# The second mixer's queries: VectorE instead of ScalarE makes the two scaled copies out of the PSUM bank

## The chip, the cores and the metric

The kernel runs on one core of a Trainium2 chip. The metric is the device time of one execution in microseconds (us); smaller is better. Names of engines: PE is TensorE (PEld its weight loads), DVE is VectorE, ACT is ScalarE, POOL is GpSimd, and SP is the queue that issues the weight loads from memory. A bank is one of the eight PSUM banks, 128 partitions by 512 float32.

## What is computed

The program is a whole network of two blocks on a sequence of 256 tokens and width 1024, all in float32. The stage touched here is the mixer of the last layer: queries, keys and values per head of 64, root-mean-square norms of each query and key head, windowed attention with a sink for 12 heads and attention over a memory for 4 heads. Cut to that:

```python
# l = 1, the second mixer
kv   = rmsnorm_2(h, kv_norm) @ w_kv
k    = rmsnorm_2(kv[..., :256].reshape(B, S, 4, 64), k_norm);  v = kv[..., 256:]
proj = rmsnorm_2(h, norm_mix[1]) @ w_in[1]                     # 1024 columns, 16 heads
main, mq = proj[..., :768], proj[..., 768:]
q    = rmsnorm_2(main.reshape(B, S, 12, 64), q_norm[0])        # mean of squares by head, times a gain
main_out = swa_sink_attention(q, k, v, sinks[0])               # scores - slope*distance, window 128, sink
mqh  = rmsnorm_2(mq.reshape(B, S, 4, 64), mem_q_norm[1])
mem_out  = memory_attention(mqh, mk, mv)
h = h + concat([main_out, mem_out]) @ w_out[1]
h = h + (relu(rmsnorm_2(h, norm_mlp[1]) @ w_up[1]) ** 2) @ w_down[1]
```

## The kernel before

Every weight matrix comes as a stream of half chunks of 128 x 2048 float32. For each half chunk ACT rounds the weights to a high part (`high_parts`, L639), and DVE takes the rest as a low part (`low_parts`, L1624, the line of `low_parts` in the profile); PE multiplies high by high, low by high and high by low. PE needs the low part only after the first 8 matmuls of a half chunk. There are 3 slots of high parts and 2 of low parts, and each engine is an ordered list written by hand: an instruction that waits holds up everything behind it on its engine. SP loads a half chunk into one of 3 raw slots, after DVE has made the low part of the one that lay there.

The queries of the second mixer are the product `inb`: four half chunks, named ("inb", 0) to ("inb", 3), each of which leaves one PSUM bank with 256 query features of 256 tokens (two tiles of 128 features, that is four heads). The first three hold the windowed heads, the last one the memory heads. From each bank ACT makes three things in `take_queries`: the squares (L998), and two scaled copies (L1001), one of the upper 64 partitions and one of the lower 64, into the two halves of `q_swa`; the other half of each stays zero, so that a matmul over 128 partitions gives one head's scores. The scale is the gain of the norm over 8, in `small`, made by DVE (L2219, L2220). PE takes the mean of the squares by head (`query_means_b`, L1510), ACT the root (`query_roots`, L1007), DVE the inverse (`take_inverses`, L2150 and L2151). Roots scale the slope tiles on POOL (L613), inverses go into the exponentials.

Then `attention("swa", ...)` runs on all engines over 12 heads ("units"), two scores ahead. For unit u: scores on PE (L1281), row maxima on DVE (`maxima`, L1724 and L1736), exponentials on ACT (L711, L720), row sums and the scaling of the probabilities on DVE (`normalise`, L1773 to L1777), the turn of them on PE (`turn`, L1318), a copy of that on ACT (`turned`, L735) and the product with the values on PE (L1295), whose result DVE takes out (L1791, L1792). The fourth half chunk of `inb` is multiplied after the scores of the first two units (`last_half` on PE, `last_queries` on ACT). DVE's list has at the first unit, as filling, `take_inverses(2)`, which begins with the low part of the next weights ("outb").

The semaphores that the text names: `head_sq` counts the squares of ACT, `half_done` the half chunks that PE is through with, `lin_free` the emptied banks (`empty_lin` signals, `lin_emptied` waits).

Of the kernel before, what the change touches and what calls it, by code (L numbers as in the profile page):

```python
# [12 lines left out]
ALU = mybir.AluOpType  # L13
ACT = mybir.ActivationFunctionType
AX = mybir.AxisListType

P = 128
# [6 lines left out]
HD = 64  # L24
# [7 lines left out]
SWA_HEADS = 12  # L32
SWA_TILES = SWA_HEADS * HD // P
# [174 lines left out]
def build(nc, x_in, mem_in, mem2_in, wstream, experts, vecs_in, bc_in, final_g, rel_in, keys_in, pool_in,  # L208
          consts_in, onehot_in, cnt_in, scratch, out):
    LIN, LAST, MISC, EARLY = plan()  # L210
    ctx = ExitStack()
    with ctx:
        def sb(name, shape, dt=F32):
            return ctx.enter_context(nc.sbuf_tensor(name, shape, dt))
# [3 lines left out]
        def sem(name):  # L218
            sems[name] = ctx.enter_context(nc.semaphore(name))
            return sems[name]  # L220
# [22 lines left out]
        def part(at, *shape):  # L243
            n = int(np.prod(shape))
            v = arena[:, at:at + n]
            if len(shape) == 2:
                v = v.rearrange("p (a b) -> p a b", a=shape[0])
            if len(shape) == 3:
                v = v.rearrange("p (a b c) -> p a b c", a=shape[0], b=shape[1])
            if len(shape) == 4:  # L250
                v = v.rearrange("p (a b c d) -> p a b c d", a=shape[0], b=shape[1], c=shape[2])
            return v
# [38 lines left out]
        sq2 = part(11520, KC, S)  # L291
        raw2 = part(13568, KC, S)
        q_swa = part(0, 2, KC, S)
        k_swa = part(4096, 2, S)
        sqk = part(13568, 4, S)
        v_swa = part(5632, TB, 2, 2, P)
        alibi = part(5120, TB, S)
        slopes = part(14592, SWA_HEADS, TB, P)
# [35 lines left out]
        small = sb("small", [P, 16])  # L334
# [36 lines left out]
        memory_roots = sem("memory_roots")  # L371
        swa_out = sem("swa_out")
        v_zeros = sem("v_zeros")
        query_gains = sem("query_gains")
        out_s = sem("out_s")
        dve_chain = sem("dve_chain")
        act_chain = sem("act_chain")
# [11 lines left out]
        head_sq = sem("head_sq")  # L389
# [35 lines left out]
        def lin_bank(key):  # L425
            return banks[LIN[key] % 4]
# [13 lines left out]
        def empty_lin(ins, key):  # L440
            ins.then_inc(lin_free[LIN[key] % 4], 1)
# [4 lines left out]
        def lin_emptied(eng, key):  # L446
            eng.wait_ge(lin_free[LIN[key] % 4], LIN[key] // 4 + 1)

        def misc_emptied(eng, key):
            eng.wait_ge(misc_free[MISC[key] % 4], MISC[key] // 4 + 1)  # L450

        def gain(name):
            a, n = VEC[name]
            return vecs[:, a:a + n]
# [168 lines left out]
        def _(act):  # L623
# [160 lines left out]
            for j in range(4):  # L784
                product(("q", j))
                src = lin_bank(("q", j)).rearrange("p (a b) -> p a b", a=2)
# [84 lines left out]
            for l in range(2):  # L871
                key = ("mkr", "ab"[l])
# [121 lines left out]
            def take_queries(key, t, dst, gain_):  # L994

                product(key)
                src = lin_bank(key).rearrange("p (a b) -> p a b", a=2)
                act.activation(sq2[:, t, :], src, ACT.Square).then_inc(head_sq, 1)  # L998
                for c in range(2):
                    lo, hi = c * HD, (c + 1) * HD  # L1000
                    e = act.activation(dst[lo:hi, c], src[lo:hi], ACT.Copy, scale=gain_[lo:hi])  # L1001
                empty_lin(e, key)
# [36 lines left out]
            act.activation(sqk[:, 0:2, :], k_swa[:, :, :], ACT.Square).then_inc(head_sq, 1)  # L1039
            roots(("kr",), sqk[:, 2:4, :])  # L1040
            def queries(j):
                g = 10 if 2 * j < SWA_TILES else 11
                t = slice(2 * j, 2 * j + 2)
                take_queries(("inb", j), t, q_swa[:, :, t, :], small[:, g:g + 1])

            def last_queries():

# [7 lines left out]
                empty_misc(act.activation(query_root[:, 3, :], misc_bank(key)[:, 0:8], ACT.Identity,  # L1055
                                          bias=small[:, 9:10]), key)

            act.wait_ge(query_gains, 1)
            queries(0)
            queries(1)  # L1060
            query_roots(("qr", 0), 0)
# [10 lines left out]
        def _(pe):  # L1072
# [275 lines left out]
            b = fill_misc(("bias",))  # L1348
# [19 lines left out]
            b = fill_misc(("subm",))  # L1368
# [6 lines left out]
            for j in range(4):  # L1375
                b = fill_misc(("sub", j))
# [11 lines left out]
            for name, buf in (("u", 0), ("o", 1)):  # L1388
                features(buf, **split_made(name))
                for l in range(2):  # L1390
                    if buf == 0:
                        pe.wait_ge(head_sq, l + 1)
                        b = fill_misc(("mkr", "ab"[l]))
# [170 lines left out]
            b = fill_misc(("kr",))  # L1564
# [19 lines left out]
            def memory_scores(h, qb):  # L1584

                if h == 0 and qb == 0:
                    misc_emptied(pe, ("qr", 3))
                return [(q_swa[:, h % 2, SWA_TILES + h // 2, qb * P:(qb + 1) * P], memk[:, 1, h // 2, :])]

            attention("swa", SWA_HEADS, 1, 2,  # L1590
                      lambda u, qb: [(q_swa[:, u % 2, u // 2, qb * P:(qb + 1) * P], k_swa[:, u // 6, :]),
                                     (slopes[:, u, qb, :], alibi[:, qb, :])],
                      lambda u: [lambda kb: v_swa[:, kb, u // 6, u % 2, :]],
                      [None, None, lambda: query_means_b(3)], last_half, after=("memb", memory_scores))
            attention("memb", MEM_HEADS, 1, 2, memory_scores,
# [6 lines left out]
        def _(dve):  # L1602
            def do(ins):

                chain(dve, ins, dve_chain)
# [11 lines left out]
            def low_parts(upto):  # L1617

                for n in range(halves[0], min(upto, NHALF)):
                    dve.wait_ge(hi_ready, n + 1)  # L1620

                    if n >= LO:
                        dve.wait_ge(half_done, n - LO + 1)
                    dve.tensor_tensor(w_lo[:, n % LO, :, :], raw[:, n % RAW, :, :],  # L1624
                                      w_hi[:, n % HI, :, :].bitcast(F32), ALU.subtract).then_inc(lo_ready, 1)
                halves[0] = max(halves[0], upto)

            def product(key):

                low_parts(LAST[key] + 1)  # L1630
                wait_lin(dve, key)

            def rows2(ap):
                return ap.rearrange("p (a b) -> p a b", a=2)
# [286 lines left out]
            for j in range(4):  # L1921
                key = ("cout", j)
                product(key)
                g = gate_c[:, 2 * j:2 * j + 2, :]
# [10 lines left out]
            for j in range(4):  # L1935
                key = ("aout", j)
                product(key)
                g = gate_a[:, 2 * j:2 * j + 2, :]
# [4 lines left out]
                hi, lo = op_hi[:, 0, 2 * j:2 * j + 2, :], op_lo[:, 0, 2 * j:2 * j + 2, :]  # L1943
# [145 lines left out]
            for j in range(4):  # L2089
                ins = low_block(0, j)  # L2090
# [71 lines left out]
            def half_tile(t0):  # L2162

                def f(h):
                    lo = HD * (h % 2)
                    return lo, lo + HD, 1, t0 + h // 2, S
                return f
# [18 lines left out]
            def mlp(l):  # L2186
# [14 lines left out]
                for g in range(4):  # L2201
# [4 lines left out]
                    if g:  # L2206
# [10 lines left out]
            do(dve.memset(v_swa[:, :, :, 0, HD:P], 0.0))  # L2217
            dve.memset(v_swa[:, :, :, 1, 0:HD], 0.0).then_inc(v_zeros, 1)
            do(dve.tensor_scalar(small[:, 10:11], gain("qn"), HD ** -0.5, None, ALU.mult))  # L2219
            dve.tensor_scalar(small[:, 11:12], gain("mqnb"), HD ** -0.5, None, ALU.mult).then_inc(query_gains, 1)  # L2220
            do(dve.tensor_scalar(neg_sink, bc[:, 4 * HD:4 * HD + SWA_HEADS], -1.0, None, ALU.mult))
            low_parts(LAST[("kvb", 1)] + 2)
            misc_emptied(dve, ("kr",))
            do(dve.reciprocal(sqk[:, 2:4, :], sqk[:, 2:4, :]))
            at_point(dve.scalar_tensor_tensor(k_swa[:, :, :], k_swa[:, :, :], gain("kn"), sqk[:, 2:4, :], ALU.mult,
                                              ALU.mult), "k_swa")

            def take_inverses(j):
                low_parts(LAST[("inb", j)] + 2)
                query_inverses(("qr", j), j)  # L2230
# [5 lines left out]
            def memory_inverses():  # L2236
# [2 lines left out]
                dve.wait_ge(memory_roots, 1)  # L2239
                do(dve.tensor_scalar(query_neg[:, 3, :], query_inv[:, 3, :], -1.0, None, ALU.mult))  # L2240

            take_inverses(0)
            take_inverses(1)
            attention("swa", SWA_HEADS, 1, 2, swa_extra, half_tile(0),
                      [lambda: take_inverses(2), None, None, memory_inverses], after="memb")
            attention("memb", MEM_HEADS, 1, 2, lambda u: {}, half_tile(SWA_TILES), begun=True)
            mlp("b")

# [97 lines left out]
```

## Time and profile before

| what | us |
|---|---|
| median of 3 runs | 1714.71 (1712.36 to 1716.21) |
| the profiled execution, its own time | 1712.17 |
| its span in the profile | 1710.3 |
| PE busy | 1507.9 (88%) |
| DVE busy | 1099.8 (64%) |
| ACT busy | 757.0 (44%) |
| stage of this change | about 1430 to 1505 |

All positions below are us from the start of the span of the profiled execution, whose own time is 1.9 us more than the span. An engine's busy time is summed over its instructions; neighbouring instructions overlap a little, so that starts, not durations, tell how far apart two of them lie. A row of a timeline with "x2" merges two instructions, and its duration is that of both.

### The profile page before, as it was taken

How to read it: one execution, taken by the hardware profiler on the slowest of the kernel's cores; microseconds unless marked ns; L12 is line 12 of the kernel's file. 1: busy time of each engine (PE TensorE's matmuls, PEld its weight loads, DVE VectorE, ACT ScalarE, POOL GpSimd, SP SyncE). 2: the span in 40 equal slices, each digit the busy share in tenths (PEclk: the TensorE clock that was granted, in tenths of full speed). 3: DMA queues.
4: the chain of work that ended last, by engine and by line, in shares of the span. 5: the costliest groups of instructions: out<-in, count | busy, mean ns of one | idle time of the engine just before them, and what ended most of it. 6: DMA issues, size and time to landing. Idle time of an engine off the chain costs nothing.

```text
span 1710.3 us, 19980 instructions
## 1 busy us (share of the span) xinstructions
PE 1507.9 (88%) x7512; PEld 1116.0 (65%) x7512; DVE 1099.8 (64%) x2001; ACT 757.0 (44%) x1394; POOL 274.8 (16%) x317
## 2 busy tenths in 40 slices
PE   7999999999997877777777777778999999899999
PEld 7999989988983322232222222237788888778887
DVE  5459646765586666666666677457576556757654
ACT  5544555444443333333343343335455336755532
POOL 0000000000024333333333333312000001100000
PEclk9999999999999999999999999999999999999999
DMA  6744444453489999999999999963255553126553
GB/s 235 257 173 173 148 148 148 172 173 124 166 317 420 421 421 422 421 422 421 422 420 422 420 400 422 416 269 110 99 201 194 196 195 126 57 82 214 180 192 121
DMA packets 71040, 442.06 MB, mean 258 GB/s; under 512 B 7031, under 2 KB 9343, under 8 KB 25504
## 3 DMA queue, kind: packets, MB, share of 16 engines
q0 software_dynamic: 36864, 268.45, 37.9%
q1 hardware_dynamic: 30208, 163.59, 27.8%
q10 hardware_dynamic: 3872, 8.75, 1.5%
q8 instruction: 59, 0.97, 0.2%
q14 instruction: 37, 0.30, 0.0%
HBM read 439.70 MB, written 2.63 MB: 259 GB/s over the span
## 4 chain that ended last, share of the span: by engine, by line
PE 62%; DMA 24%; DVE 8%; ACT 3%; issue 2%; POOL 0%; ACTq 0%; SPq 0%; DVEq 0%; POOLq 0%
DMA arena<-experts,xn 24%; PE banks L1126 18%; PE banks L1155 18%; PE banks L1473 8%; PE banks L1186 7%; PE banks L1191 4%; DVE arena L2030 2%; DVE w_lo L1624 1%; PE banks L1281 1%; PE banks L1233 1%; PE banks L1304 1%; ACT xn L924 1%; ACT xn L928 1%; ACT xn L917 1%; PE banks L1318 1%
## 5 line engine op out<-in xcount | busy, mean ns | idle before, releaser
L1473 PE MATMUL banks<-arena,xn 128*128 128x512 f32 x1024 | 482.6, 617 | 158.4 <-ACT xn L928 158.4
L1624 DVE TENSOR_TENSOR w_lo<-raw,w_hi 128x2048 fp32r<-128x2048 f32 x154 | 352.5, 2290 | 221.7 <-PE banks L1155 102.5
L1473 PEld LDWEIGHTS banks<-arena,xn 128*128 128x128 f32 x1024 | 189.6, 194 | 449.4 <-ACT xn L928 255.7
L2030 DVE CUSTOM_DVE_ANT_0 arena<-arena,banks 128x1024 f32<-128x1024 f32 x256 | 312.3, 1220 | 213.6 <-DMA arena<-experts,xn 213.5
L639 ACT ACTIVATE w_hi<-raw 128x2048 fp32r<-128x2048 f32 x154 | 294.9, 1916 | 205.9 <-PE banks L1155 124.9
L574 POOL DMA_INDIRECT arena<-experts,xn x256 | 243.1, 950 | 433.8 <-PE banks L1473 383.9
L1126 PE MATMUL banks<-op,w_hi 128*128 128x256 f32 x2016 | 273.5, 285 | 2.3 <-ACT op L664 2.3
L1126 PEld LDWEIGHTS banks<-op,w_hi 128*128 128x128 f32 x2016 | 254.4, 192 | 6.8 <-ACT op L664 3.6
L1155 PE MATMUL banks<-w_hi,op 128*128 128x512 f32 x896 | 226.0, 392 | 0.0
L917 ACT ACTIVATE xn<-xn,stat 128x2 f32<-128x2 f32 x128 | 37.8, 295 | 395.0 <-DVE xn L2030 395.0
L1155 PEld LDWEIGHTS banks<-w_hi,op 128*128 128x128 f32 x896 | 168.3, 189 | 34.8 <-issue 0.3
L1126 PE MATMUL banks<-op,w_lo 128*128 128x256 f32 x1008 | 142.5, 284 | 2.4 <-DVE w_lo L1624 2.3
L1126 PEld LDWEIGHTS banks<-op,w_lo 128*128 128x128 f32 x1008 | 130.1, 192 | 3.2 <-DVE w_lo L1624 3.2
L561 POOL TENSOR_TENSOR stat<-stat,small 128x2 f32<-128x2 f32 (+1 forms) x12 | 7.9, 657 | 748.0 <-DVE stat L1642 725.5
L1186 PE MATMUL banks<-op,w_hi 128*128 128x512 f32 x496 | 124.6, 393 | 0.0
L1155 PE MATMUL banks<-w_lo,op 128*128 128x512 f32 x448 | 120.6, 391 | 0.0
L1186 PEld LDWEIGHTS banks<-op,w_hi 128*128 128x128 f32 x496 | 89.1, 189 | 15.7
L1155 PEld LDWEIGHTS banks<-w_lo,op 128*128 128x128 f32 x448 | 84.5, 189 | 17.7
L928 ACT ACTIVATE xn<-consts,xn 128x128 f32<-128x128 f32 x256 | 88.8, 394 | 4.2
L1191 PEld LDWEIGHTS banks<-op,w_lo 128*128 128x128 f32 x512 | 70.1, 190 | 5.0
L1191 PE MATMUL banks<-op,w_lo 128*128 128x256 f32 x512 | 72.1, 282 | 0.0
L924 ACT ACTIVATE xn<-xn 128x1 f32<-128x1 f32 x256 | 61.4, 287 | 4.2
(237 smaller groups left out, 1190.5 us busy)
## 6 DMA issues: line engine op xcount, KB each, us to landing
raw<-wstream SPq DMA_DIRECT2D x154, 1024.0 KB, 5.1
arena<-experts,xn POOLq DMA_INDIRECT x256, 13.1
xn<-mem_in ACTq DMA_DIRECT2D x2, 1024.0 KB, 5.1
scratch<-scratch ACTq DMA_DIRECT2D x1, 1536.0 KB
x<-x_in SPq DMA_DIRECT2D x2, 512.0 KB, 4.9
arena<-scratch ACTq DMA_DIRECT2D x1, 1024.0 KB, 7.4
arena<-keys_in ACTq DMA_DIRECT2D x1, 1024.0 KB, 5.0
out_dram<-x SPq DMA_DIRECT2D x4, 256.0 KB, 2.0
```

The costliest lines, as they stand in the source:

```text
L574: pool.indirect_dma_start(rows[:, k % GSLOTS, :], None, experts, bass.IndirectOffsetOnAxis(ap=expert[:, k // PAIRS, at:at + 1], axis=0))\
L639: act.activation(w_hi[:, n % HI, :, :], raw[:, n % RAW, :, :], ACT.Copy).then_inc(hi_ready, 1)
L917: act.activation(gact[:, s:s + 2], dots[:, s:s + 2], ACT.Gelu, scale=stats("ffn")[3][:, k // PAIRS:k // PAIRS + 1]).then_inc(gelu_ready, 1)
L924: act.activation(wact[:, s + e:s + e + 1], gact[:, s + e:s + e + 1], ACT.Copy, scale=weight[:, k // PAIRS, at:at + 1]).then_inc(wact_ready, 1)
L928: act.activation(diag[:, s + e, :], ident, ACT.Copy, scale=wact[:, s + e:s + e + 1])\
L1126: mm = pe.matmul(lin_bank(key)[:, tokens_], l, m, start=start, stop=stop, skip_group_check=bool(amid) or not (first and last))
L1155: mm = pe.matmul(lin_bank(key), a[:, src, k0 + kc, tb * P:(tb + 1) * P], w[:, :, kc, :], start=start, stop=stop, skip_group_check=True)
L1186: pe.matmul(b, hi[:, kc, f], op[:, :, src, kc, :], start=(kc == 0), stop=False, skip_group_check=True)
L1191: mm = pe.matmul(high, lo[:, kc, f], op_hi[:, src, kc, :], start=False, stop=(kc == KC - 1), skip_group_check=True)
L1473: mm = pe.matmul(sums[:, n, :], diag[:, s, :], rows[:, s, D + n * CW:D + (n + 1) * CW], start=(at == 0), stop=(at == PAIRS - 1), skip_grou ...
L1624: dve.tensor_tensor(w_lo[:, n % LO, :, :], raw[:, n % RAW, :, :], w_hi[:, n % HI, :, :].bitcast(F32), ALU.subtract).then_inc(lo_ready, 1)
L2030: dve.tensor_tensor_reduce(u, u, token_rows[k // PAIRS][:, :, :], 1.0, 0.0, ALU.mult, ALU.add, dots[:, s:s + 1]).then_inc(dot_ready, 1)
```

## The change

The squares stay on ACT. The two scaled copies of each `inb` bank move to DVE, which waits for ACT's squares of that bank, makes both copies and signals the bank as empty. PE now waits, at units 0, 4 and 8 and at the first memory head, for the emptied bank of the queries that it is to read. The wait of ACT on the gains (`query_gains`) goes, since DVE makes the gains itself.

```diff
@@ ACT
             def queries(j):
-                g = 10 if 2 * j < SWA_TILES else 11
-                t = slice(2 * j, 2 * j + 2)
-                take_queries(("inb", j), t, q_swa[:, :, t, :], small[:, g:g + 1])
+                key = ("inb", j)
+                product(key)
+                act.activation(sq2[:, 2 * j:2 * j + 2, :], lin_bank(key).rearrange("p (a b) -> p a b", a=2), ACT.Square)\
+                   .then_inc(head_sq, 1)
...
-            act.wait_ge(query_gains, 1)
             queries(0)
@@ PE
             def memory_scores(h, qb):
 
                 if h == 0 and qb == 0:
+                    lin_emptied(pe, ("inb", 3))
                     misc_emptied(pe, ("qr", 3))
...
+            def window_scores(u, qb):
+
+                if u % 4 == 0 and qb == 0:
+                    lin_emptied(pe, ("inb", u // 4))
+                return [(q_swa[:, u % 2, u // 2, qb * P:(qb + 1) * P], k_swa[:, u // 6, :]),
+                        (slopes[:, u, qb, :], alibi[:, qb, :])]
@@ DVE
+            def take_queries(j):
+
+                key = ("inb", j)
+                low_parts(LAST[key] + 1)
+                g = 10 if 2 * j < SWA_TILES else 11
+                src = rows2(lin_bank(key))
+                dve.wait_ge(head_sq, 5 + j)
+                for c in range(2):
+                    lo, hi = c * HD, (c + 1) * HD
+                    ins = dve.tensor_scalar(q_swa[lo:hi, c, 2 * j:2 * j + 2, :], src[lo:hi], small[lo:hi, g:g + 1],
+                                            None, ALU.mult)
+                empty_lin(ins, key)
...
+            take_queries(0)
+            take_queries(1)
             take_inverses(0)
+            take_queries(2)
             take_inverses(1)
+
+            def last_queries():
+
+                take_queries(3)
+                take_inverses(2)
+
             attention("swa", SWA_HEADS, 1, 2, swa_extra, half_tile(0),
-                      [lambda: take_inverses(2), None, None, memory_inverses], after="memb")
+                      [last_queries, None, None, memory_inverses], after="memb")
```

DVE's list of before from the last low part ahead of the first unit's maxima to the inverses of the second half chunk (L2150 and L2151 are the inverses, L1724 and L1736 the maxima of units 0 and 1, the first of them named in the last row):

```order
L1624 TENSOR_TENSOR w_lo<-raw,w_hi 128x2048
L2150 RECIPROCAL arena<-arena 128x8
L2151 TENSOR_SCALAR arena<-arena 128x8
L1624 TENSOR_TENSOR w_lo<-raw,w_hi 128x2048
L2150 RECIPROCAL arena<-arena 128x8
L2151 TENSOR_SCALAR arena<-arena 128x8
L1724 TENSOR_REDUCE nmax<-banks 128x1 x2
```

The same place in the list of the changed kernel, where all lines of this part are numbered 5 higher and L2242 is a scaled copy of queries:

```order
L2242 TENSOR_SCALAR arena<-banks,small 64x512 x2
L1629 TENSOR_TENSOR w_lo<-raw,w_hi 128x2048
L2242 TENSOR_SCALAR arena<-banks,small 64x512 x2
L2155 RECIPROCAL arena<-arena 128x8
L2156 TENSOR_SCALAR arena<-arena 128x8
L1629 TENSOR_TENSOR w_lo<-raw,w_hi 128x2048
L2242 TENSOR_SCALAR arena<-banks,small 64x512 x2
L2155 RECIPROCAL arena<-arena 128x8
L2156 TENSOR_SCALAR arena<-arena 128x8
L1729 TENSOR_REDUCE nmax<-banks 128x1 x2
```

Three pairs of copies have come in: ahead of the low part of the third half chunk, ahead of the first inverses, and ahead of the second inverses.

DVE's list of before at the first two units of attention, from the maxima of unit 2 to those of unit 3 (L1773 to L1777 are `normalise` of unit 1):

```order
L1724 TENSOR_REDUCE nmax<-banks 128x1 x2
L1736 TENSOR_SCALAR nmax<-nmax,arena 128x1 x2
L1624 TENSOR_TENSOR w_lo<-raw,w_hi 128x2048
L2150 RECIPROCAL arena<-arena 128x8
L2151 TENSOR_SCALAR arena<-arena 128x8
L1773 TENSOR_TENSOR ssum<-ssum,esink 128x2
L1774 RECIPROCAL rsum<-ssum 128x2
L1777 TENSOR_SCALAR arena<-arena,rsum 128x128
L1777 TENSOR_SCALAR arena<-arena,rsum 128x256
```

The same place in the changed kernel:

```order
L1729 TENSOR_REDUCE nmax<-banks 128x1 x2
L1741 TENSOR_SCALAR nmax<-nmax,arena 128x1 x2
L1629 TENSOR_TENSOR w_lo<-raw,w_hi 128x2048
L2242 TENSOR_SCALAR arena<-banks,small 64x512 x2
L2155 RECIPROCAL arena<-arena 128x8
L2156 TENSOR_SCALAR arena<-arena 128x8
L1778 TENSOR_TENSOR ssum<-ssum,esink 128x2
L1779 RECIPROCAL rsum<-ssum 128x2
L1782 TENSOR_SCALAR arena<-arena,rsum 128x128
L1782 TENSOR_SCALAR arena<-arena,rsum 128x256
```

The fourth pair of copies now stands between the low part and the inverses, ahead of `normalise` of unit 1.

## Rows read from the trace of the kernel before

**Rows 1.** The page: busy time by engine, and the granted clock in 40 slices.

```profile
PE 1507.9 (88%) x7512; PEld 1116.0 (65%) x7512; DVE 1099.8 (64%) x2001; ACT 757.0 (44%) x1394; POOL 274.8 (16%) x317
...
PEclk9999999999999999999999999999999999999999
```

**Rows 2.** The chain that ended last, in time order: start, duration, what.

```profile
1433.15 11.51 PE banks L1126 x96
...
1461.46 1.33 PE banks L1281 x8
1462.81 0.63 DVE nmax L1724 x2
...
1463.92 2.20 DVE w_lo L1624
...
1466.87 0.56 DVE arena L1777 x2
1467.47 0.55 PE banks L1318 x3
...
1505.29 16.36 PE banks L1155 x72
```

**Rows 3.** Timeline of PE: start, duration, engine, line, idle before and its releaser.

```profile
1446.33 1.12 PE L1126 MATMUL banks<-op,w_lo 128*128 128x256 f32 x8
...
1456.49 1.12 PE L1126 MATMUL banks<-op,w_lo 128*128 128x256 f32 x8
...
1461.30 1.48 PE L1281 MATMUL banks<-arena 128*128 128x128 f32 x8
...
1467.47 0.55 PE L1318 MATMUL banks<-consts,arena 128*128 128x128 f32 x3 [2.41 <-DVE arena L1777]
```

**Rows 4.** Timeline of DVE, same columns.

```profile
1439.00 2.29 DVE L1624 TENSOR_TENSOR w_lo<-raw,w_hi 128x2048 fp32r<-128x2048 f32 x1 [0.31 <-PE banks L1126]
...
1447.37 2.43 DVE L1624 TENSOR_TENSOR w_lo<-raw,w_hi 128x2048 fp32r<-128x2048 f32 x1
1453.52 0.20 DVE L2150 RECIPROCAL arena<-arena 128x8 f32<-128x8 f32 x1 [3.71 <-ACT arena L1007]
...
1463.84 2.28 DVE L1624 TENSOR_TENSOR w_lo<-raw,w_hi 128x2048 fp32r<-128x2048 f32 x1
1466.04 0.20 DVE L2150 RECIPROCAL arena<-arena 128x8 f32<-128x8 f32 x1
```

**Rows 5.** Timeline of ACT, same columns.

```profile
1444.69 0.60 ACT L998 ACTIVATE arena<-banks 128x512 f32<-128x512 f32 x1 [1.96 <-PE banks L1126]
1445.18 1.36 ACT L1001 ACTIVATE arena<-banks,small 64x512 f32<-64x512 f32 x2
...
1451.33 0.60 ACT L998 ACTIVATE arena<-banks 128x512 f32<-128x512 f32 x1 [2.69 <-PE banks L1126]
...
1453.22 0.27 ACT L1007 ACTIVATE arena<-banks,small 128x8 f32<-128x8 f32 x1
...
1461.49 0.60 ACT L998 ACTIVATE arena<-banks 128x512 f32<-128x512 f32 x1 [0.22 <-PE banks L1126]
```

**Rows 6.** DVE groups by shape, whole span: busy, mean ns | idle before.

```profile
L1971 DVE COPY arena<-arena 128x256 f32<-128x256 f32 x16 | 4.7, 291 | 7.4 <-ACT arena L894 7.1
...
L1802 DVE COPY arena<-banks 128x256 f32<-128x256 f32 x8 | 3.4, 423 | 17.7 <-PE banks L1304 17.6
...
L1805 DVE CAST op<-banks 128x512 fp32r<-128x512 f32 x4 | 2.8, 692 | 1.9 <-PE banks L1304 1.9
```

**Rows 7.** Timeline of DVE in the last up product.

```profile
1566.52 1.28 DVE L2199 TENSOR_REDUCE arena<-banks 128x256 f32<-128x512 f32 x2
1567.72 1.22 DVE L1675 CAST op<-arena 128x2048 fp32r<-128x2048 f32 x1
1568.97 2.30 DVE L1677 TENSOR_TENSOR op<-arena,op 128x2048 fp32r<-128x2048 f32 x1
```

**Rows 8.** Waits in 1430 to 1510: who for whom, us in total, times, longest.

```profile
PE banks L1318 <- DVE arena L1777: 5.0, 5, 2.4
...
PE banks L1295 <- ACT arena L735: 0.6, 1, 0.6
...
PE banks L1304 <- ACT arena L720: 0.3, 2, 0.2
```

More of the change, by code:

```diff
@@ L373, in build @@
         v_zeros = sem("v_zeros")
-        query_gains = sem("query_gains")
         out_s = sem("out_s")
@@ L1586, in memory_scores @@
                 if h == 0 and qb == 0:
+                    lin_emptied(pe, ("inb", 3))
                     misc_emptied(pe, ("qr", 3))
                 return [(q_swa[:, h % 2, SWA_TILES + h // 2, qb * P:(qb + 1) * P], memk[:, 1, h // 2, :])]
-            attention("swa", SWA_HEADS, 1, 2,
-                      lambda u, qb: [(q_swa[:, u % 2, u // 2, qb * P:(qb + 1) * P], k_swa[:, u // 6, :]),
-                                     (slopes[:, u, qb, :], alibi[:, qb, :])],
+            def window_scores(u, qb):
[3 more added lines that the diff above has]
+                        (slopes[:, u, qb, :], alibi[:, qb, :])]
+            attention("swa", SWA_HEADS, 1, 2, window_scores,
                       lambda u: [lambda kb: v_swa[:, kb, u // 6, u % 2, :]],
@@ L2219, in _ @@
             do(dve.tensor_scalar(small[:, 10:11], gain("qn"), HD ** -0.5, None, ALU.mult))
-            dve.tensor_scalar(small[:, 11:12], gain("mqnb"), HD ** -0.5, None, ALU.mult).then_inc(query_gains, 1)
+            do(dve.tensor_scalar(small[:, 11:12], gain("mqnb"), HD ** -0.5, None, ALU.mult))
             do(dve.tensor_scalar(neg_sink, bc[:, 4 * HD:4 * HD + SWA_HEADS], -1.0, None, ALU.mult))
```

## The prediction

> **What bounds the kernel now.** I read the page first, then the chain that ended last, then the timelines of the three engines around the queries. The page shows PE busy 88% of the span, at the full granted clock in every slice [rows 1], so a change pays only where PE stands still, or costs where it makes PE stand still longer. The chain shows whose work this is [rows 2]: from 1433.15 to the end of the scores of unit 2 it is PE almost alone, and no ACT instruction of `take_queries` is in it. At 1462.81 the chain leaves PE for DVE: maxima of unit 2, then the low part L1624 of the next weights for 2.20 us, the inverses, `normalise` of unit 1, and only then PE's turn at 1467.47. PE's timeline has the same place as an idle time of 2.41 us that ends with DVE's L1777 [rows 3]. It is the longest of PE's waits for L1777, which sum to 5.0 us between 1430 and 1510; what ACT makes PE wait for there is 0.6 + 0.3 us [rows 8]. So in this stage DVE is the engine that ends PE's waits, and ACT hardly ever.
>
> **The change part by part.** ACT loses four pairs of copies of 1.36 us each [rows 5], 5.4 us in all. None of it is in the chain [rows 2], so I count it as 0. What covers it before is PE's own row of half chunks, in which ACT waits for PE ahead of the squares of the second and third half chunk (1.96 and 2.69 us idle [rows 5]). Where that cover is gone, behind the fourth half chunk, the next step on ACT is the copy of unit 0's turned probabilities, and PE's wait for such copies is at most 0.6 us in the whole stretch [rows 8].
>
> DVE gains four pairs. First the price of a pair, since the trace has no such instruction. The source is a PSUM bank, the shape 64 x 512. DVE's copies show what the source does: 256 elements take 291 ns out of SBUF and 423 ns out of a bank; a cast of 512 out of a bank takes 692 ns [rows 6]. Two reads of 512 elements out of banks, back to back and with no wait between, let the next instruction start 1.20 us after the first (1566.52 to 1567.72 [rows 7]). That is the price if the two copies overlap like these. If the second starts only when the first has ended, it is more: an instruction that waits for the one before starts 0.03 us after its end (1567.72 + 1.22 to 1568.97 [rows 7]), so two of 692 ns make 2 x 0.72 = 1.44 us. From below: if the copies ran at the doubled rate of the SBUF copy, 512 elements would cost what 256 cost out of a bank, 2 x 0.42 = 0.84 us. I take 1.4 us: the two copies read and write different halves of the partitions, and none of the rows of 1.20 us does that, so I stand near the slower end.
>
> The Trainium skill has a rule for either end. "VectorE: DVE Perf Modes", section "Why PSUM operands drop a tier", says that float32 out of PSUM runs at the simple rate, whatever the operation; the 423 ns beside 291 ns agree. The same page, section "Two Vector instructions with no wait between them", says that an instruction whose input or output starts in another quadrant of 32 partitions than the last one is held until the earlier ones have finished. The copies start at partitions 0 and 64, so by that rule the sum is +1.4 us, and without it +1.2 us; no row here shows which.
>
> Pairs 1 to 3. The first waits for the squares of the first half chunk and stands ahead of the low part for the third, which started at 1439.00 [rows 4]. That one moves about 0.5 us for the squares and 1.4 for the pair, so it starts near 1440.9 and ends near 1443.2; PE uses it at 1446.33 [rows 3], 3.1 us later. Cost 0. The second waits for squares that start at 1444.69 and take 0.60 [rows 5], so it runs from 1445.35 to 1446.75; then the inverses, and the low part for the fourth half chunk starts near 1447.2, where it started at 1447.37 [rows 4]. PE uses that at 1456.49 [rows 3]. Cost 0. Behind both stand SP's loads into the raw slot that each low part frees; the one that moves, by 1.9 us, is the load for the second half of the output weights, and PE comes to these weights at 1505 [rows 2]. Cost 0. The third waits for squares that end at 1451.93 [rows 5] and ends near 1453.4. The inverses behind it were held until 1453.52 by ACT's root [rows 4], which followed ACT's copies at 1453.22 [rows 5]; the root now comes 1.3 us sooner and the inverses start at 1453.4, the same time within 0.1 us. POOL's slope tiles start 1.3 us sooner as well. So the trade of ACT's pair for DVE's pair comes out even there, and the maxima of units 0 and 1 behind it are not late. Even if they were, PE is in the fourth half chunk until 1461.30 [rows 3].
>
> Pair 4 is the term that counts. It stands behind the low part that starts at 1463.84 and ahead of the inverses that started at 1466.04 [rows 4], so between two steps that are in the chain [rows 2]. The squares that it waits for start at 1461.49 and take 0.60 [rows 5], long done: the wait costs 0, the pair its full 1.4 us. `normalise` of unit 1 ends 1.4 us later and PE's turn starts at 1468.9, not 1467.47; its idle time grows from 2.41 to 3.8 us. Queued behind it on PE are the scores of unit 4 and everything up to the output product at 1505.29 [rows 2]. From there the chain is PE matmuls, so nothing takes the 1.4 us back.
>
> PE's new waits on emptied banks are met ahead of time: unit 0's scores at about 1452 need pair 1 (done by 1441), unit 4's pair 2, unit 8's pair 3, the memory heads' pair 4, done near 1467.5, with six units still to come between. Cost 0.
>
> The sum is 0 + 0 + 0 + 1.4 = +1.4 us, with bounds +0.84 and +1.44. Against the profiled execution's own 1712.17 us this gives 1713.6. That execution is 2.5 us under the median of the three runs. The four executions shown average (1712.17 + 1712.36 + 1714.71 + 1716.21) / 4 = 1713.9; I put the sum on that, **1715.3 us**. It is +0.08%. The three runs alone lie 3.85 us apart, which is 0.22% of the time, so about 0.2% (3.4 us) is the least that can be told from no change.
>
> **The rivals.** (a) The loss is taken back: the chain behind the turn changes hands many times, and where PE or ACT is last and not DVE, part of 1.4 us may vanish. For it: PE's waits for L1777 are 5 in number and 5.0 us in sum, so at other units PE is not waiting for DVE [rows 8]. Against it: PE itself is late by then, as unit 4's scores stand behind the turn. Result 0 to +0.8 us, 1713.9 to 1714.7. (b) Faster: ACT was the hidden limit, and the 5.4 us off its list come off the time. That needs ACT's pairs in the chain, and they are not in it [rows 2]; all that ACT ends of PE's waits is 0.9 us [rows 8]. At full price 1713.9 - 5.4 + 1.4 = 1709.9, at the price of the rows 1713.9 - 0.9 + 1.4 = 1714.4. (c) Slower by more than 0.2%: the low part for the fourth half chunk comes late. It now stands behind two waits on squares. It must start by 1454.2 to be ready for 1456.49 [rows 3], and I have it at 1447.2, 7.0 us of margin; to cost 3.4 us it would have to be 10.4 us later than I think. Then the time is 1713.9 + 1.4 + 3.4 = 1718.7 and up. Nothing in the rows asks for it. (d) The pair is hidden altogether because PE's wait at 1467.47 has another releaser than the one named. Then the time is 1713.9. The chain and the timeline name the same instruction [rows 2, 3], which speaks against it.
>
> **How the numbers follow.** Forecast (+0.8 to +1.5 us) 0.68; (a) 0.13; (b) 0.04; (c) 0.05; (d) 0.10. The range is the spread of runs around these: the lowest case but (b) is 1713.9, and a run can lie 2 us lower, as 1712.36 does against the average; the highest but (c) is 1715.4, and a median can lie some 3 us over it. So 1711.9 to 1718.6. The forecast, (a) and (d) are within 0.2%; (c) is slower, (b) faster in part, and from the cases within 0.2% the spread of the runs takes some to either side, more to the slower: faster 0.05, within 0.2% 0.85, slower 0.10.
>
> **What the profile after would show.** DVE has four pairs of 64x512 rows of about 0.69 us each, their second starting 0.6 to 0.7 us after the first; the fourth pair starts near 1466.1. PE's idle time ahead of the turn of unit 1 is 3.8 us instead of 2.41. The root of the second half chunk ends near 1452.3, and the maxima of unit 0 start within 0.3 us of where they did. Between 1433 and 1462 PE has no new idle time. The output product starts 1.4 us later, and the rest of the span has its old length. I am wrong if PE waits on a low part before 1462, if the fourth pair is much longer than 1.5 us, or if the stretch from the turn to 1505 comes out shorter or longer by more than 0.5 us.

## The result and the profile after

| kernel | median us | runs | ratio to before, 95% interval |
|---|---|---|---|
| before | 1714.59 (1711.74 to 1716.86) | 20 | |
| changed | 1717.09 (1713.28 to 1719.21) | 20 | 1.0014 (1.0008 to 1.002) |

The change costs 0.14%, or about 2.4 us. That lies within what I had called no change (0.2%) and inside the range, but it is clear of zero, and it is more than the 1.4 us of my sum. The profiled execution took 1716.94 us, with a span of 1715.1.

The page of the changed kernel, busy time by engine and the granted clock in 40 slices:

```profile
PE 1507.8 (88%) x7512; PEld 1117.3 (65%) x7512; DVE 1105.8 (64%) x2009; ACT 751.7 (44%) x1386; POOL 275.0 (16%) x317
...
PEclk9999999999999999999999999998999999899999
```

Beside [rows 1] DVE has 6.0 us and 8 instructions more, and ACT 5.3 us and 8 less: the pairs have moved. A digit of the clock row stands for tenths, and a 9 for 90% or more, not for the full clock. Two slices have an 8. The 28th (1157.7 to 1200.6) is the first mixer, which the change doesn't touch; the 35th (1457.9 to 1500.8) is the attention of the second mixer.

DVE's timeline after, where [rows 4] are of before (start, duration, engine, line, idle before and its releaser):

```profile
1438.19 1.51 DVE L2242 TENSOR_SCALAR arena<-banks,small 64x512 f32<-64x512 f32 x2 [0.75 <-ACT arena L1043]
1439.74 2.29 DVE L1629 TENSOR_TENSOR w_lo<-raw,w_hi 128x2048 fp32r<-128x2048 f32 x1
1443.95 1.51 DVE L2242 TENSOR_SCALAR arena<-banks,small 64x512 f32<-64x512 f32 x2 [1.92 <-ACT arena L1043]
...
1450.60 1.51 DVE L2242 TENSOR_SCALAR arena<-banks,small 64x512 f32<-64x512 f32 x2 [2.34 <-ACT arena L1043]
...
1462.47 2.28 DVE L1629 TENSOR_TENSOR w_lo<-raw,w_hi 128x2048 fp32r<-128x2048 f32 x1
1464.67 1.51 DVE L2242 TENSOR_SCALAR arena<-banks,small 64x512 f32<-64x512 f32 x2
1466.21 0.20 DVE L2155 RECIPROCAL arena<-arena 128x8 f32<-128x8 f32 x1
```

The first three pairs wait for ACT's squares, the fourth follows the low part without any wait, and each takes 1.51 us. PE's timeline after, for [rows 3]:

```profile
1459.93 1.47 PE L1280 MATMUL banks<-arena 128*128 128x128 f32 x8
...
1462.88 0.82 PE L1294 MATMUL banks<-arena 128*128 128x256 f32 x4
1467.65 0.90 PE L1317 MATMUL banks<-consts,arena 128*128 128x128 f32 x3 [3.96 <-DVE arena L1782]
1468.35 2.77 PE L1280 MATMUL banks<-arena 128*128 128x128 f32 x8
1470.91 1.71 PE L1509 MATMUL banks<-consts,arena 128*128 128x2 f32 x8
1472.48 1.63 PE L1294 MATMUL banks<-arena 128*128 128x256 f32 x4
...
1478.10 1.48 PE L1280 MATMUL banks<-arena 128*128 128x128 f32 x8
...
1481.82 0.55 PE L1317 MATMUL banks<-consts,arena 128*128 128x128 f32 x3 [1.59 <-DVE arena L1782]
```

The idle time ahead of unit 1's turn is 3.96 us (2.41 before). Behind it the same eight score matmuls that take 1.47 us at 1459.93 take 2.77 us, and they are back at 1.48 us from 1478.10. The windows say why (columns: window, length, busy time of PE, PEld, DVE, ACT and POOL with counts, granted clock, DMA share, GB/s):

```profile
1459.93:1463.60 3.67, 3.67 (x25) 3.27 (x23) 2.12 (x5) 2.40 (x4) 1.41 (x4) 1.00 0.00 0
...
1467.65:1509.70 42.05, 38.09 (x197) 32.09 (x198) 32.95 (x120) 25.10 (x78) 1.65 (x1) 0.89 0.12 40
1509.70:1715.10 205.40, 201.26 (x1018) 170.96 (x1016) 121.02 (x96) 89.97 (x82) 0.69 (x1) 1.00 0.49 164
```

and, in steps of 2 us:

```profile
1466.00:1468.00 2.00, 0.34 (x2) 0.35 (x3) 1.80 (x9) 0.00 (x0) 0.00 (x0) 0.72 0.87 266
1468.00:1470.00 2.00, 2.00 (x9) 1.88 (x8) 1.49 (x7) 1.37 (x5) 0.00 (x0) 0.50 0.60 234
...
1474.00:1476.00 2.00, 2.00 (x10) 1.91 (x9) 1.63 (x6) 1.19 (x5) 0.00 (x0) 0.50 0.00 0
1476.00:1478.00 2.00, 2.00 (x11) 1.68 (x10) 0.61 (x2) 0.74 (x4) 1.18 (x1) 0.72 0.00 0
1478.00:1480.00 2.00, 2.00 (x15) 1.84 (x13) 1.96 (x4) 1.67 (x6) 0.47 (x1) 1.00 0.00 0
```

The same stretch of the kernel before, from the turn to the output product:

```profile
1467.47:1504.94 37.47, 33.72 (x197) 28.20 (x198) 32.81 (x120) 25.13 (x78) 1.65 (x1) 1.00 0.16 56
```

The clock was at the lower of its two levels (0.50 of full speed, 1.2 instead of 2.4 GHz) for 10 us, from 1466.9, still in the gap, to 1477.1. From unit 2's scores to the output product the changed kernel takes 49.77 us (1459.93 to 1509.70), the one before 43.64 us (1461.30 to 1504.94). Of the 6.13 us more, 1.55 are the longer gap and 4.58 come behind it. The part behind the stretch is as long as it was (205.40 us against 205.36), and the part ahead of the stretch happened to be 1.37 us shorter, which makes the span 4.8 us longer. So this one execution lost 6.1 us in the stretch, while the two medians are 2.5 us apart: either the kernel before falls to the lower level too in other executions, or the changed one does not always. That is what the experiments are for.

### The profile page after: what moved, and what is told of

Same layout as the page of the kernel before. It is cut to its first block, busy times and chain, and to the rows that moved or that the text cites. A ratio compares the mean times of both kernels' runs of the same rounds, so it can differ in the third digit from the quotient of the medians.

```text
span 1715.1 us, 19981 instructions
## 1 busy us (share of the span) xinstructions
PE 1507.8 (88%) x7512; PEld 1117.3 (65%) x7512; DVE 1105.8 (64%) x2009; ACT 751.7 (44%) x1386; POOL 275.0 (16%) x317
## 4 chain that ended last, share of the span: by engine, by line
PE 61%; DMA 25%; DVE 8%; ACT 3%; issue 2%; POOL 0%; ACTq 0%; SPq 0%; DVEq 0%; POOLq 0%
DMA arena<-experts,xn 25%; PE banks L1125 18%; PE banks L1154 18%; PE banks L1472 8%; PE banks L1185 7%; PE banks L1190 4%; DVE arena L2035 2%; PE banks L1280 1%; DVE w_lo L1629 1%; PE banks L1232 1%; PE banks L1303 1%; ACT xn L923 1%; ACT xn L927 1%; ACT xn L916 1%; PE banks L1317 1%
```

## The experiments

I held two theories. A: the whole loss is DVE's 1.5 us at the fourth pair, and what the longer gap does to PE's clock. Its rivals: the three other pairs or the new waits cost (B), the clock costs nothing in the end (C), only the changed kernel has the clock trouble (D), the clock costs the same at any gap (E). After the first four runs A became A2, which adds that the kernel before pays for the clock too, in some of its executions. "Stretch" is always the time from the start of unit 2's scores to the start of the output product in the profiled execution. It is 43.64 us before and 49.77 us in the changed kernel.

**DVE's delay alone, in the kernel before.**

```diff
@@ kernel before, DVE
+            def filled():
+                low_parts(LAST[("inb", 2)] + 2)
+                for c in range(2):
+                    lo, hi = c * HD, (c + 1) * HD
+                    dve.scalar_tensor_tensor(part(9600, 2, S)[lo:hi], k_swa[lo:hi], gain("kn")[lo:hi],
+                                             sqk[lo:hi, 2:4, :], ALU.mult, ALU.mult)
+                take_inverses(2)
...
-                      [lambda: take_inverses(2), None, None, memory_inverses], after="memb")
+                      [filled, None, None, memory_inverses], after="memb")
```

> The kernel before, with two extra DVE instructions (64x512 out of SBUF, one per half of the partitions, results unused) between the low part and the inverses at unit 1; ACT still makes all query copies. Theory A (the whole loss is DVE's time at this one place, and what it does to PE's clock): like the changed kernel, PE idle ahead of unit 1's turn near 4.0 us instead of 2.41, ratio to before 1.001 to 1.002, and in the profile, if the idle time is near 4 us, some matmuls behind it at half clock. Rival B (the loss comes from the moved waits, the emptied banks or the three other pairs): idle 4.0 us but ratio 1.000 to 1.0005, since all of those are absent.

Measured: median 1715.84 us (11 runs), ratio 1.0011 (1.0002 to 1.002). PE's timeline:

```profile
1467.36 0.90 PE L1318 MATMUL banks<-consts,arena 128*128 128x128 f32 x3 [3.94 <-DVE arena L1777]
1468.06 2.64 PE L1281 MATMUL banks<-arena 128*128 128x128 f32 x8
...
1472.41 1.48 PE L1281 MATMUL banks<-arena 128*128 128x128 f32 x8
```

With none of the change in it but the delay, the gap is 3.94 us, PE falls to the lower level behind it (for some 3 us here, not 10), and the interval of the ratio covers the 1.0014 of the changed kernel. The upper end that B allowed (1.0005) is inside the interval too, so this run alone does not exclude B.

**The gap filled with matmuls, in the changed kernel.** DVE's list is untouched.

```diff
@@ changed kernel, PE, in turn(i)
-                    pe.wait_ge(p_ready, TB * (ITEM0[kind] + i + 1))
                     b = fill_misc(("T", kind, i))
+                    if kind == "swa" and i == 1:
+                        for _ in range(10):
+                            pe.matmul(b[:, 0:S], ident, k_swa[:, 0, :], start=True, stop=True, skip_group_check=True)
+                    pe.wait_ge(p_ready, TB * (ITEM0[kind] + i + 1))
```

> The changed kernel, with ten extra 128x256 float32 matmuls on PE in the gap ahead of unit 1's turn, into the bank that the turn then overwrites; DVE's list is untouched. Theory A (the DVE delay of 1.5 us plus a clock that falls to its lower level in the gap of 4 us): the gap is filled for about 2.5 us, the granted clock stays 1.00 from 1460 to 1510, the stretch from unit 2's scores to the output product is 45.1 us (43.6 before plus 1.5), and the ratio is 1.0007 to 1.0011. Rival C (the clock is without effect, the stages behind are bound by DVE anyway): the stretch stays at the 49.8 us of the changed kernel.

Measured: 1714.05 us, ratio 0.9999 (0.999 to 1.0008). As this was better than I had expected, I ran it again beside the changed kernel on one chip:

> The changed kernel as it is, once more, to stand on one chip beside the next one. Theory A2: 2.3 us over before again, ratio 1.001 to 1.002; a half clock behind the 4 us gap in this profile too, though its length may differ from the 10 us of the first.

> The changed kernel with ten extra matmuls in PE's gap ahead of unit 1's turn, as before, beside the changed kernel on the same chip. Theory A2: 2 to 3 us faster than the changed kernel, level with before, though DVE's list and the turn's start are the same as in the changed kernel to 0.2 us. Rival C (the first timing of it was a lucky sample): less than 1 us faster than the changed kernel.

Measured: changed 1717.12 us (1.0016, 1.0007 to 1.0026); with the filled gap 1714.22 us (0.9999, 0.999 to 1.0009). PE's timelines, first of the changed kernel again, then of the filled one:

```profile
1468.32 0.90 PE L1317 MATMUL banks<-consts,arena 128*128 128x128 f32 x3 [3.96 <-DVE arena L1782]
1469.02 2.77 PE L1280 MATMUL banks<-arena 128*128 128x128 f32 x8
```

```profile
1462.36 1.48 PE L1280 MATMUL banks<-arena 128*128 128x128 f32 x8
...
1465.96 4.48 PE L1314 MATMUL banks<-arena,consts 128*128 128x256 f32 x20
1470.28 0.49 PE L1320 MATMUL banks<-consts,arena 128*128 128x128 f32 x3
1470.61 1.48 PE L1280 MATMUL banks<-arena 128*128 128x128 f32 x8
```

Unit 1's turn starts 7.72 us after unit 2's scores in the changed kernel (1467.65 - 1459.93) and in its repeat (1468.32 - 1460.60), and 7.92 us in the filled one, which is even 0.2 us later. Yet the filled one is 2.9 us faster in the median, with a stretch of 45.66 us (45.64 in its first run) against 49.80 us, at the full clock throughout. Idle time turned into useless work pays 2.9 us. Rival C is out. I had also mis-sized the filling: ten matmuls took 4.3 us and not 2.5, as each is two instructions (x20 in the row).

**The same in the kernel before**, five matmuls in its gap of 2.41 us:

> The kernel before, with five extra 128x256 matmuls on PE in the gap ahead of unit 1's turn (about 2.2 us of the 2.41 us idle), nothing else. Theory A2 (the kernel before already loses time to half clock behind this gap in some executions; the changed kernel loses 1.5 us of DVE time plus a little more half clock): faster than before by 1 to 2.5 us, ratio 0.9985 to 0.9994. Rival D (before never pays for the clock there, only the changed kernel does): ratio 1.000.

Measured: 1712.54 us, ratio 0.9992 (0.9983 to 1.0001), 1.3 us below the kernel before by the medians (1713.86). The fall is of the size that A asks for, but the interval ends just above 1, so by itself it does not exclude D. What does is worked out below, from all runs together.

**The fourth pair later**, at unit 5 (`last_queries` makes only the inverses, and `lambda: take_queries(3)` stands as sixth filling):

> The changed kernel with the fourth pair of copies moved from unit 0 to unit 5 on DVE's list, the other three pairs as changed. Theory A: PE's idle time ahead of unit 1's turn is 2.4 us as before, no half clock there, the pair costs 0 to 1.5 us at unit 5; ratio 1.000 to 1.001. Rival B (pairs 1 to 3 or the new waits cost): ratio stays at 1.001 or more with the idle time back at 2.4 us.

Measured: 1714.5 us, ratio 1.0001 (0.9992 to 1.001). Half of what A expected of the profile did not come:

```profile
1467.61 0.55 PE L1317 MATMUL banks<-consts,arena 128*128 128x128 f32 x3 [2.41 <-DVE arena L1782]
1467.99 2.40 PE L1280 MATMUL banks<-arena 128*128 128x128 f32 x8
...
1476.78 1.48 PE L1280 MATMUL banks<-arena 128*128 128x128 f32 x8
...
1486.59 0.55 PE L1317 MATMUL banks<-consts,arena 128*128 128x128 f32 x3 [0.91 <-DVE arena L1782]
1489.37 0.55 PE L1317 MATMUL banks<-consts,arena 128*128 128x128 f32 x3 [0.28 <-DVE arena L1782]
```

The gap is 2.41 us, the same as before, and this execution fell to the lower level all the same, for 7 us. So a gap of 2.41 us is enough, in some executions, and the profile of the kernel before, with 1.00 behind the same gap, had shown me one in which it was not. This is still a form of the changed kernel, so it does not speak against D by itself. Pairs 1 to 3 and the new waits are all in this kernel, and it is level with before; B's 1.001 is the very end of the interval. With the loss found again in the filler's kernel, which has neither, and with no new idle time of PE ahead of 1462 in the profile of the changed kernel, nothing is left that speaks for B. The pair at unit 5 opened gaps of 0.91 and 0.28 us there, 1.2 of its 1.5 us.

**Twice the dose:** the fourth pair made a second time, into unused memory.

```diff
@@ changed kernel, DVE, in take_queries(j)
+                if j == 3:
+                    for c in range(2):
+                        lo, hi = c * HD, (c + 1) * HD
+                        ins = dve.tensor_scalar(part(9600, 2, S)[lo:hi], src[lo:hi], small[lo:hi, g:g + 1], None,
+                                                ALU.mult)
                 empty_lin(ins, key)
```

> The changed kernel with the fourth pair made twice (the second into unused memory): 1.5 us more on DVE at the one place. Theory A: idle time ahead of unit 1's turn 5.5 us, half clock behind it in most executions; slower than before by 3.0 us of DVE plus 2 to 5 us of clock, ratio 1.003 to 1.0047. Rival E (no dose effect of the clock): the second pair adds just 1.5 us to the changed kernel, ratio 1.0023.

Measured: 1719.2 us (7 runs), ratio 1.0034 (1.0023 to 1.0046).

```profile
1469.77 0.90 PE L1317 MATMUL banks<-consts,arena 128*128 128x128 f32 x3 [5.49 <-DVE arena L1782]
1470.46 2.77 PE L1280 MATMUL banks<-arena 128*128 128x128 f32 x8
```

Against before that is 5.3 us, of which 3.1 are the gap (5.49 - 2.41). The point lies within A's range (1.003 to 1.0047). E's 1.0023 is the very end of the interval: unlikely, not excluded.

**The gap taken away.** DVE stands idle for 5 us ahead of the maxima of unit 2, and the low part of the output weights could be made there:

```diff
@@ DVE, in attention()
                     normalise(kind, i)
+                    if kind == "swa" and i == 0:
+                        low_parts(LAST[("inb", 3)] + 1)
```

In the changed kernel:

> The changed kernel with the low part of the output weights (2.28 us) moved ahead of the maxima of unit 2, into DVE's idle time of 5 us. Theory A: PE's idle time ahead of unit 1's turn falls from 3.96 to about 1.8 us, the clock stays at 1.00, ratio 0.999 to 0.9998, faster than before by about 0.7 us or more. Rival B: the turn waits for something else next (ACT's exponentials of unit 2, POOL), and the gain is under 1 us against the changed kernel.

In the kernel before:

> The kernel before with the low part of the output weights made ahead of the maxima of unit 2, in DVE's idle time. Theory A2: idle time ahead of unit 1's turn falls from 2.41 to about 0.3 us, no half clock behind it; faster than before by 2.1 us plus 1 to 2 us of clock, ratio 0.9976 to 0.9982. Rival (another releaser takes over, the exponentials of ACT or the copy of unit 0's turn): ratio 0.999.

And in the kernel before with the second low part left until after attention as well (`low_parts` goes from `memory_inverses`):

> The kernel before with the first low part of the output weights made early as in the run with that alone, and the second one (2.28 us, ahead of the inverses of the memory heads) left until after attention. Theory A: PE's idle time of 1.39 us ahead of unit 4's turn goes too, another 0.5 to 1.4 us faster, ratio 0.997 to 0.9976. Rival: POOL's inverses of the memory heads or the later load of weights take the gain back, ratio as with the first alone.

Measured: 1711.8 us (0.9983, 0.9974 to 0.9992), 1710.23 us (0.9978, 0.9969 to 0.9987) and 1709.61 us (0.9976, 0.9967 to 0.9985). The first is faster than A had allowed (0.999 to 0.9998), the other two lie within the ranges. PE's timelines of the first and of the second:

```profile
1468.61 0.55 PE L1317 MATMUL banks<-consts,arena 128*128 128x128 f32 x3 [1.75 <-DVE arena L1782]
1469.00 1.48 PE L1280 MATMUL banks<-arena 128*128 128x128 f32 x8
```

```profile
1463.93 0.55 PE L1318 MATMUL banks<-consts,arena 128*128 128x128 f32 x3 [0.21 <-DVE arena L1777]
1465.32 1.58 PE L1281 MATMUL banks<-arena 128*128 128x128 f32 x8 [0.84 <-ACT arena L720]
...
1474.61 0.55 PE L1318 MATMUL banks<-consts,arena 128*128 128x128 f32 x3 [1.38 <-DVE arena L1777]
```

and the same turn, of unit 4, in the third:

```profile
1476.67 0.55 PE L1318 MATMUL banks<-consts,arena 128*128 128x128 f32 x3 [0.50 <-DVE arena L1777]
```

The first still has the change in it and a gap 0.66 us shorter than the kernel before (1.75 against 2.41), and it is 2.9 us faster by the medians: the other 2.3 us are more than the gap can give, and its clock is 1.00 in the whole stretch. In the second the gap ahead of the turn is gone (0.21 us) and ACT is next, with 0.84 us; a part of what ACT does late there is the pair of copies of the fourth bank. Moving the second low part too took the idle time ahead of unit 4's turn from 1.38 to 0.50 us and the stretch from 42.54 to 41.65 us; in the median it brought 0.6 us more, within the spread of both.

**The changed kernel in the best order found:** both low parts moved as above, the fourth pair at unit 5.

> The changed kernel with DVE's list put in another order: the first low part of the output weights early, the second after attention, the fourth pair at unit 5. Both DVE and ACT are then free at unit 1. Theory A2: PE's gap ahead of unit 1's turn 0.2 us, and the 0.84 us of waiting on ACT that was left when the kernel before had its low parts moved goes too; the pair costs up to 0.9 us at unit 5; ratio 0.997 to 0.9978. Rival: the pair at unit 5 costs its whole 1.5 us and opens a new gap, ratio 0.998 or more.

Measured: 1711.68 us, ratio 0.9981 (0.9972 to 0.999). It missed A's range: the pair at unit 5 opens the gaps of 0.91 and 0.28 us again, and of ACT's 0.84 us the release of ACT took away only 0.23:

```profile
1467.04 1.58 PE L1280 MATMUL banks<-arena 128*128 128x128 f32 x8 [0.61 <-ACT arena L719]
...
1481.56 0.55 PE L1317 MATMUL banks<-consts,arena 128*128 128x128 f32 x3 [0.91 <-DVE arena L1782]
```

The kernel before with its two low parts moved has the lowest median (1709.61 us), 4.3 us or 0.24% below the kernel before. Its interval overlaps those of the kernel with one low part moved and of the changed kernel in this order, so which of the three is fastest is not shown.

**Does the kernel before pay for the clock?** (rival D) Seven of the kernels above have the full clock in their whole stretch, as the profile of the kernel before has. So their stretches tell what each edit is worth with the clock out of play, and the ratios tell what it is worth on average. In us, against 43.64 and against before (the ratio times 1714.5):

| kernel | stretch, full clock | time, with its interval | time less stretch |
|---|---|---|---|
| changed, low part early | -0.66 | -2.9 (-4.5 to -1.4) | -2.2 |
| before, low part early | -1.10 | -3.8 (-5.3 to -2.2) | -2.7 |
| before, both low parts moved | -1.99 | -4.1 (-5.7 to -2.6) | -2.1 |
| changed, reordered | -0.76 | -3.3 (-4.8 to -1.7) | -2.5 |
| before, gap filled | +0.31 | -1.4 (-2.9 to +0.2) | -1.7 |
| changed, gap filled | +2.00 | -0.2 (-1.7 to +1.4) | -2.2 |
| the same again | +2.02 | -0.2 (-1.7 to +1.5) | -2.2 |

If D were right, the two columns would agree; in all seven the value of the stretch lies above the interval of the time. So the kernel before loses about 2 us more on average in this stretch than the other kernels do, and its profiled execution did not lose them; that execution is also 2.4 us under the median of 20. This takes for granted that an edit changes nothing outside the stretch. Behind it, all these spans are 205.3 to 205.5 us long.

**What a pair costs.** Both copies of every pair made from and to the first 64 partitions, so the queries of the odd heads are left out:

> The changed kernel with both copies of every pair made from and to the first 64 partitions (the queries of the odd heads are left out), to see what the change of partitions costs: if the second copy waits for the first one's end only because it starts at another partition, a pair here takes 1.25 to 1.3 us instead of 1.51, and its second copy starts 0.6 us after the first instead of 0.75. Rival: 1.51 us as well, and the price is that of the operation.

Measured: one profiled execution, from which only the pair is read.

```profile
L2242 DVE TENSOR_SCALAR arena<-banks,small x8: 732/736/742, 1439.8 to 1467.0; 64x512 f32<-64x512 f32 x8
```

```profile
1466.29 1.40 DVE L2242 TENSOR_SCALAR arena<-banks,small 64x512 f32<-64x512 f32 x2
1467.61 0.19 DVE L2155 RECIPROCAL arena<-arena 128x8 f32<-128x8 f32 x1
```

The first is the line's own view (shortest, median and longest in ns), the second DVE's timeline. A pair takes 1.40 us, not 1.51: the switch between the two copies costs 0.11 us, and the copy itself is 736 ns, not the 692 ns that I had taken from the cast. The instruction behind the pair, which starts at the first partition again, comes 1.32 us after the pair's start here and 1.54 us in the changed kernel (1464.67 to 1466.21), so both switches together cost 0.22 us of DVE's time. Both of my expectations had a half of the answer.

## Why the prediction was right and where it fell short

- **What bounds the kernel, right:** at the one place where PE waits, DVE is late, and ACT's 5.4 us brought nothing.
- **Pairs 1 to 3 at cost 0, right.** The low parts are ready at 1442.0 and 1448.3, PE uses them at 1444.97 and 1455.13. The maxima of unit 0 start 7.32 us ahead of unit 2's scores, 7.29 us before. PE has no new idle time ahead of 1462. The late fourth pair (ratio 1.0001, with the first three in it) shows the same by its time.
- **Pair 4 at +1.4 us, right, and a little low.** It is 1.51 us, above my upper bound of 1.44 us, and the gap grew by 1.55 us. I chose the end near 1.44 us because the copies switch halves; without any switch the next instruction comes 1.32 us after the pair's start, where I had 1.20 us, and the switches add 0.22 us. The copy costs 736 ns where I had 692 ns. By the rule of the Trainium skill that I had set beside it ("VectorE: DVE Perf Modes", "Two Vector instructions with no wait between them"), the second copy is held until the first has finished; the trace agrees, 1.51 us with the switch and 1.40 us without it.
- **The new waits on emptied banks at cost 0, right:** none of PE's waits in the stretch has such a releaser.
- **"The sum is 0 + 0 + 0 + 1.4": a term is missing.** The step that failed is the first one, "at the full granted clock in every slice", from which I went on to price a longer gap by its length alone. The row of nines did not say that: a 9 is 90% or more, and that execution's mean clock was 0.987. Its trace has eleven stretches of 3.4 or 6.8 us at the lower level. One of them, in an earlier part of the network:

```profile
696.55 8.83 PE L1473 MATMUL banks<-arena,xn 128*128 128x512 f32 x16 [2.26 <-ACT xn L928]
```

```profile
697.50:701.50 4.00, 4.00 (x7) 1.54 (x5) 3.10 (x9) 1.23 (x5) 0.93 (x1) 0.57 1.01 418
```

The second row, in the columns of the windows above, has the clock at 0.57 from 697.5 to 701.5. Of PE's ten idle times of 2.2 to 2.8 us in that trace, five have the lower level behind them, and the one of 2.41 us ahead of 1467.47 is among the five that don't. The five of 3.2 to 5.4 us all have it (PE's first wait, at the start of the span, is left out). So a rise from 2.41 to 3.8 us had a price that the trace of before could have shown. In the profiles of the changed kernel, of its repeat, of the filler, of the late pair and of the double dose, the clock is at its lower level behind this gap for 3 to 10 us. My own sign of being wrong came up with it: from the turn to the output product the changed kernel takes 42.05 us, before 37.47, and I had allowed 0.5 us of difference.

What the clock costs on average: filling the gap brings 2.9 us in the changed kernel (1717.12 to 1714.22) and 1.3 us in the kernel before (1713.86 to 1712.54), though the filling itself lengthens the stretch a little. The missing term is the difference between the two kernels, 1.6 us; with 1.55 us of gap it makes 3.1 us. Measured were 2.5 us by the medians of 20 runs and 2.7 on the other chip, which leaves about 1 us for the term. So its size is 1 to 1.6 us; the medians of 11 runs are too uncertain to say more. The measured +2.4 us lies inside the range only because the range holds the spread of whole runs; it is outside the +0.8 to +1.5 us of the forecast.

- **"From there nothing takes the 1.4 us back", right:** output product to the end is 205.40 us, before 205.36. Within the stretch nothing is taken back either: with the gap filled and the full clock, the turn is 1.75 us later than before (7.92 - 6.17, counted from unit 2's scores) and the stretch 2.02 us longer.
- **Rivals:** (a), (b) and (d) are out by the ratio, (c) by the low parts. A rival was missing: that a longer gap costs more than itself. One profile cannot show what other executions do behind a gap, but the other gaps of the same trace can.

What stays open: how often each kernel falls to the lower level, and what decides between 3 and 10 us. The profiles are one each, and the mean clock of whole runs (0.986 for the kernel before, 0.984 to 0.988 for the others) moves too little against its own spread to count it. No kept profile of the kernel before shows the fall behind this gap: that it pays for it rests on the comparison of stretches and times above.

## What to carry to other kernels

Moving work from one engine to another is priced at the place in the receiver's list, not by the busy shares: three of four pairs were free and the fourth cost its whole length, because it stood between a maximum and the scaling that PE waits for. Look at where the receiving engine is idle and move its list there first; here 2.28 us of weight work moved into 5 us of idle time brought 0.22%, more than the change cost. And an idle time of some microseconds on TensorE has two prices, its length and what the clock does behind it; one profile with a full clock behind a gap does not show that the second price is zero. Look at what the same trace has behind its other idle times of that length, by windows and not by the page's row of digits.

## What the runs showed of the hardware that I had not expected

- PE's clock fell to the lower level behind a gap of 2.41 us that followed on some 30 us of almost unbroken matmuls, and stayed there for 7 us while PE was busy; another execution with the same gap did not fall. Behind gaps of 3.94 and 3.96 us the lower level lasted 3 and 10 us. In this stretch it was not seen behind gaps of 1.75 us and less.
- In the whole trace of the kernel before, five of ten idle times of 2.2 to 2.8 us have the lower level behind them, and all five of 3.2 to 5.4 us, but for PE's wait at the start of the span. One more fall, at 257 us, has no idle time right ahead of it.
- Ten useless matmuls in a gap of 3.96 us are worth 2.9 us of a kernel of 1715 us. Five in a gap of 2.41 us brought 1.3 us by the medians, with an interval that just reaches no gain.
- A scaled copy of 64x512 float32 out of a bank takes 736 ns on DVE, 676 ns on ACT. A pair of them whose second starts at another partition costs DVE 1.54 us until the next instruction, and 1.32 us when all start at the first.
